# Layer C: the product of decay matrix and x as three 64 by 64 blocks per head on three tiles of TensorE

### Which function is being tuned?

```python
def body(S, inp):
    xc, bc, cc, dtc = inp
    acum = jnp.cumsum(dtc * A, axis=1)
    seg = acum[:, :, None] - acum[:, None, :]
    lm = jnp.exp(jnp.where(causal, seg, -jnp.inf))
    cb = jnp.einsum('btgn,bsgn->btsg', cc, bc)
    y = jnp.einsum('btsg,btsgh,bsgh,bsghp->btghp', cb, lm, dtc, xc)
    y = y + jnp.einsum('btgn,bghpn->btghp', cc, S) * jnp.exp(acum)[..., None]
    al = acum[:, -1]
    S = jnp.exp(al)[..., None, None] * S + jnp.einsum('bsgn,bsgh,bsghp->bghpn', bc, jnp.exp(al[:, None] - acum) * dtc, xc)
    return S, y
...
y = y + d_skip.astype(F32).reshape(G_C, HPG_C)[..., None] * xs
y = y.reshape(...) * jax.nn.silu(z.astype(F32)).reshape(...)
y = rms_norm(y, g_y.reshape(G_C, D_INNER_C // G_C)).reshape(B, L, D_INNER_C)
```

### Which lines change?

For units of 128 tokens, the one matmul per head over all 128 source and target tokens becomes three of 64 by 64: early sources to early targets, early sources to late targets, late sources to late targets; the block of late sources and early targets, which the causal mask makes zero, is not computed. The first two write the upper and lower partitions of one bank, the third writes the lower partitions of a second bank, which is the one that also holds `B_CB`. VectorE therefore adds two banks, the second over 64 partitions, and the matmuls that fill `B_CB` wait for `intra_used` where they waited for `cbm_made`. Units of 32 tokens keep the one matmul per head and get their one addition split in two by columns.

```diff
-            psum[0:2], psum[2], psum[3], psum[4], psum[5], psum[6], psum[7], psum[4], psum[3])
+            psum[0:2], psum[2], psum[3], psum[4], psum[5], psum[6], (psum[7], psum[5]), psum[4], psum[3])
...
                 done(dve, s["intra_full"], x)
-                V.tensor_tensor(yb[0:R, :], yb[0:R, :], B_INTRA[0:R, :], ALU.add).then_inc(s["intra_used"], 1)
+                if x.sample:
+                    cy(V.tensor_tensor(yb[0:R, 0:256], yb[0:R, 0:256], B_INTRA[0][0:R, 0:256], ALU.add))
+                    V.tensor_tensor(yb[0:R, 256:GW], yb[0:R, 256:GW], B_INTRA[0][0:R, 256:GW], ALU.add).then_inc(s["intra_used"], 1)
+                else:
+                    cy(V.tensor_tensor(yb[:, :], yb[:, :], B_INTRA[0][:, :], ALU.add))
+                    V.tensor_tensor(yb[PC:P, :], yb[PC:P, :], B_INTRA[1][PC:P, :], ALU.add).then_inc(s["intra_used"], 1)
...
-                done(pe, s["cbm_made"], prv)
+                done(pe, s["intra_used"], prv)
                 T(B_CB[0:R, 0:P], y[:, 0, off:off + R], c["ident"][:, :])
...
+                if alone(cur):
+                    done(pe, s["m_made"], cur)
+                    turned(prv)
+                pe.wait_ge(s["xdt_made"], 1)
                 done(pe, s["m_made"], cur)
-                if alone(cur):
-                    turned(prv)
                 done(pe, s["intra_used"], prv)
                 for n in range(HPG):
-                    ins = M(B_INTRA[0:R, n * PC:(n + 1) * PC], ed[0:R, n, 0:R], xdt[0:R, n * PC:(n + 1) * PC], start=True, stop=True)
+                    own = slice(n * PC, (n + 1) * PC)
+                    if cur.sample:
+                        ins = M(B_INTRA[0][0:R, own], ed[0:R, n, 0:R], xdt[0:R, own], start=True, stop=True)
+                        continue
+
+                    M(B_INTRA[0][0:PC, own], ed[0:PC, n, 0:PC], xdt[0:PC, own], start=True, stop=True)
+                    M(B_INTRA[0][PC:P, own], ed[0:PC, n, PC:P], xdt[0:PC, own], start=True, stop=True)
+                    ins = M(B_INTRA[1][PC:P, own], ed[PC:P, n, PC:P], xdt[PC:P, own], start=True, stop=True)
                 ins.then_inc(s["intra_full"], 1)
```

### What does the profiler show before the change?

The page is one execution under the profiler, slowest core; times in us unless marked ns, Lnnn a source line. Parts: engine busy times, 40 slices in busy tenths (PEclk is TensorE's granted clock), DMA queues, the critical chain, the costliest instruction groups (busy, mean ns, idle before and its releaser), DMA issues. The chain is left out here.

```text
span 2934.6 us, 43851 instructions
## 1 busy us (share of the span) xinstructions
PE 2751.4 (94%) x15882; PEld 2278.1 (78%) x15882; DVE 1716.7 (58%) x3940; ACT 1273.9 (43%) x2617; POOL 45.7 (2%) x165
## 2 busy tenths in 40 slices
PE   6999998799999995899999999899999999699999
PEld 3788886478888784688877888688877888478887
DVE  3344434545555554588887888877887788631111
ACT  4455554434444443244554545445454554421000
POOL 0000000100000000000000000000000000000000
PEclk9999999899999997899999999899999999699999
DMA  4222121432333324533334333433344332232321
GB/s 179 100 92 85 75 84 71 134 102 105 106 113 113 116 102 144 149 102 100 88 103 135 90 91 105 135 102 101 102 123 128 91 101 73 93 119 87 114 86 59
DMA packets 272054, 307.84 MB, mean 105 GB/s; under 512 B 49943, under 2 KB 206106, under 8 KB 269754
## 3 DMA queue, kind: packets, MB, share of 16 engines
q1 hardware_dynamic: 269938, 300.73, 32.2%
q10 hardware_dynamic: 1992, 5.48, 0.5%
HBM read 221.85 MB, written 84.30 MB: 104 GB/s over the span
## 5 line engine op out<-in xcount | busy, mean ns | idle before, releaser
L2203 PE MATMUL bank<-h_high,region 128*128 128x256 f32 (+1 forms) x3072 | 591.9, 293 | 7.6 <-DMA h_low<-h1T_low_d 7.6
L2203 PEld LDWEIGHTS bank<-h_high,region 128*128 128x128 f32 x3072 | 489.4, 191 | 45.3 <-issue 30.3
L2203 PE MATMUL bank<-h_low,region 128*128 128x256 f32 (+1 forms) x1536 | 437.2, 285 | 0.0
L2203 PEld LDWEIGHTS bank<-h_low,region 128*128 128x128 f32 x1536 | 292.7, 191 | 0.0
L2028 DVE SCALAR_TENSOR_TENSOR conv_acc<-u,convw,conv_acc 128x256 f32<-128x256 f32 (+1 forms) x576 | 247.1, 484 | 25.1 <-ACT conv_acc L1910 22.7
L2194 PE MATMUL bank<-wz_high,h_high 128*128 128x512 f32 (+1 forms) x544 | 224.4, 413 | 5.2 <-DVE region L2119 4.6
L2420 PE MATMUL bank<-region,yT_high 128*128 128x512 f32 (+1 forms) x544 | 212.5, 391 | 4.2 <-DVE yT_low L2386 4.2
L2194 PE MATMUL bank<-region,h_high 128*128 128x512 f32 (+1 forms) x544 | 216.3, 398 | 0.0
L2194 PE MATMUL bank<-wz_high,h_low 128*128 128x512 f32 (+1 forms) x544 | 216.1, 397 | 0.0
L2394 DVE TENSOR_TENSOR x_in<-x_in,bank 128x512 f32<-128x512 f32 (+1 forms) x34 | 23.3, 687 | 272.9 <-PE bank L2420 272.9
L1480 PE MATMUL bank<-region,h0T_high 128*128 128x512 f32 (+1 forms) x544 | 175.5, 404 | 4.1 <-DMA h0T_low<-h0T_low_d 4.1
(11 more groups left out here) (297 smaller groups left out, 5924.8 us busy)
## 6 DMA issues: line engine op xcount, KB each, us to landing
h_high<-h1T_high_d SPq DMA_DIRECT2D x64, 512.0 KB, 5.9
h_low<-h1T_low_d SPq DMA_DIRECT2D x64, 512.0 KB, 6.9
acb<-acT SPq DMA_DIRECT2D x64, 512.0 KB, 3.8
yT<-yT_t SPq DMA_DIRECT2D x64, 256.0 KB, 3.6
yT_in<-yT SPq DMA_DIRECT2D x16, 1024.0 KB, 5.3
xin<-in_x_prompt SPq DMA_DIRECT2D x16, 512.0 KB, 3.6
h0T_high_d<-hT_high SPq DMA_DIRECT2D x16, 512.0 KB, 2.6
h0T_low_d<-hT_low SPq DMA_DIRECT2D x16, 512.0 KB, 3.5
```

What stands on the lines that cost most here:

```text
L2203: ins = M(out, wt[:, k, col:col + P], y[h.par][:, k, h.h0:h.h0 + h.n], start=(k == 0 and p == 0), stop=(k == KT - 1 and p == 2))
```

### What were the times without the change?

| | before |
|---|---|
| median of 3 runs | 2938.34 us (2935.53 to 2944.42) |
| profiled execution, own time | 2936.54 us |
| its span in the profile | 2934.6 us |
| granted TensorE clock, mean | 0.965 of full speed |
| TensorE matmul busy | 2751.4 us (94%) |
| TensorE weight load busy | 2278.1 us (78%) |
| VectorE busy | 1716.7 us (58%) |
| ScalarE busy | 1273.9 us (43%) |

### What happened to the run time?

About level: a run takes 0.18% more time than it did.

The changed kernel took 2943.72 us (median of 12 runs, 2939.77 to 2946.64) against 2938.77 us for the kernel before (12 runs too): ratio 1.0018, 95% interval 1.0011 to 1.0026, so 5 us slower.

A forecast was written before the change was run, and what follows sets the result against it. The prediction took TensorE and VectorE to be about level in layer C, with TensorE hardly resting. It summed 2938 + 13 (decay product) + 3 (VectorE's addition) to about 2954 us, 8 times in 10 between 2924 and 3012 us.

The forecast's parts named there:

- VectorE's extra addition: Layer C: 0.68 us a unit, mostly absorbed in a wait except at changes of group; 0.05 us a unit, 3 us.
- a shorter product would be worth little: Layer C: the next gate product can hardly start earlier; its weight load waits for zs, 17.5 us in 24 waits.
- the product's price: Layer C's decay-matrix product: 1.9 us a unit, 0.2 more than before; 13 us over 64 units.
- a step of 72 ns: Decay product: each of 24 matmuls costs about 72 ns, the pass spacing on one small tile; 1.73 us together.
- 0.2 us for the change of shape: Decay product: estimated cost per unit of filling and emptying the array when the tile shape changes.
- two tiles side by side in layer A: Layer A's 64-row tiles: one pass per 59 ns, as if one tile's second pass ran beside the next's first.
- The predicted 16 us: Whole kernel: the two amounts added, 13 us for the decay product and 3 us for VectorE's addition.
- the forecast "slower": Whole kernel: the outcome given chance 0.55, against 0.30 for within 0.3% and 0.15 for faster.

### Why was the prediction wrong: the right path, the wrong price for the product?

- The main cause of the outcome is that the shorter product gains nothing in the 48 middle units, while VectorE's extra addition costs about 9 us outside them, around the changes of group. In a middle unit the next gate product (the matmuls of the gate z) waits for VectorE's `zs`, the operation that reads the gate's bank and so frees it. `zs` starts 6.17 us after the VectorE operation that takes up TensorE's transposes, both before and after the change (in the unit shown; 6.27 and 6.26 us in one from the middle of a group). The 48 middle units last 18.99 us on average in both kernels, although the product itself fell from 1.74 to 1.09 us. That a shorter product would be worth little was predicted, from the weight load's waits for `zs`.
- Two runs show that `zs` is what hides it. With `zs` moved up by four operations in the changed kernel, the time fell to 2908.65 us (ratio to the kernel before 0.9898, 0.9883 to 0.9913), and with the same move in the kernel before only to 2927.65 us (0.9963, 0.9949 to 0.9977). The whole change, product and extra addition together, is thus worth about 19 us, but only where `zs` doesn't hold the loop.
- The step that failed is the product's price. The prediction counted each of 24 matmuls as a step of 72 ns, added 0.2 us for the change of shape and so came to 1.9 us, longer than before, and 13 us on the end. In the changed kernel's trace the three tiles start together, 0.01 us apart, so that 48 passes make 16 rounds and not 24 steps: the second round starts 0.11 us behind the first, the other 14 follow every 0.06 us, 0.94 us from the first start to the last (1807.77 to 1808.71), and the state product starts 0.15 us later. The product takes 1.09 us.
- The trace of the kernel before could have told this. Its two tiles side by side in layer A, 8 passes in 0.71 us, were read as if the second pass of one ran beside the first of the next. In the trace the passes of the two tiles start in pairs, 0.01 us apart, at 113.61, 113.83, 113.94 and 114.05 us: rounds of both tiles, 0.11 us apart once under way. The 72 ns were a mean over four units of 32 tokens at different granted clocks. In the unit at 1219.64 us below, the granted clock was 1.00 (2.4 GHz) and the 16 passes came every 56 ns; in the one at 1556.43 us it was 0.50 (1.2 GHz), to which it had fallen after TensorE had waited 2.43 us for VectorE's convolution, and they came every 107 ns:

```profile
113.61 0.71 PE L772 MATMUL bank<-qz,ek 64*128 64x128 f32 x8
...
1219.64 1.08 PE L2275 MATMUL bank<-xdt,ed 32*32 32x64 f32 x16
...
1556.43 1.91 PE L2275 MATMUL bank<-xdt,ed 32*32 32x64 f32 x16
```

- The 0.2 us for the change of shape was an estimate that no row before the change showed. Its size was about right: the product takes some 0.15 us more than 16 rounds of 0.059 us, and from the last channel matmul to the product's first it is 0.21 us in the changed kernel (1807.56 to 1807.77) where the kernel before, in the unit shown, has 0.11 (1807.02 to 1807.13), another 0.10 us. The kernel before:

```profile
1807.02 0.28 PE L2203 MATMUL bank<-h_low,region 128*128 128x256 f32 x1
1807.13 1.90 PE L2275 MATMUL bank<-xdt,ed 128*128 128x64 f32 x16
```

- The Trainium skill, "TensorEngine Tiling (Array Packing)", Tiling Modes, says that different tiles can load weights and multiply in parallel, and that a change of the tiling mode drains the engine. The trace is in keeping with both: three matmuls start within 0.02 us, and the product's first starts 0.10 us later than in the kernel before; that a drain takes these 0.10 us is not shown.
- The Trainium skill, "TensorE: Matmul & The Clock Gate", The mechanism (under packing small matmuls), says that a weight load overlaps matmuls under way only where the row groups differ; a few lines before, it names the background weight buffer as another case. Here the first two tiles have the same rows, and the profile has the second tile's next weight load start at 1807.83, while the first tile's matmul of 1807.77 (0.27 us long) is under way; the measurement decides against the narrower sentence.

```profile
1807.83 0.13 PEld L2288 LDWEIGHTS bank<-xdt,ed 64*64 64x64 f32 x1
```

- VectorE's extra addition was predicted at 3 us in all, absorbed in the middle units and paid at the changes of group. The mechanism held and the size was too small: with a single addition the kernel took 2934.99 us, ratio 0.9988 (0.9979 to 0.9997) against 1.0018 (1.0011 to 1.0026) with both, so about 0.3%, 9 us. One place is seen in the unit in which VectorE makes weights for the next group, in the changed kernel's VectorE and TensorE timelines:

```profile
1837.09 0.68 DVE L2050 TENSOR_TENSOR yb<-yb,bank 128x512 f32<-128x512 f32 x1
1837.81 0.69 DVE L2051 TENSOR_TENSOR yb<-yb,bank 64x512 f32<-64x512 f32 x1
```

```profile
1843.78 0.63 PE L2238 MATMUL bank<-ident,yn 128*128 128x128 f32 x4 [2.45 <-ACT yn L1931]
1847.30 1.11 PE L2264 MATMUL bank<-ident,conv_acc 128*128 128x128 f32 x4 [2.90 <-DVE conv_acc L2038]
```

  In the same unit of the kernel with a single addition:

```profile
1844.19 0.63 PE L2233 MATMUL bank<-ident,yn 128*128 128x128 f32 x4 [1.70 <-ACT yn L1931]
1847.71 1.11 PE L2259 MATMUL bank<-ident,conv_acc 128*128 128x128 f32 x4 [2.89 <-DVE conv_acc L2038]
```

  `yn` is the normed `yb`, so the extra addition lies ahead of it: TensorE waits for it 2.45 us with two additions and 1.70 with one, while its next wait, for the convolution, stays at 2.9. The unit, from one start of `xdt` to the next, takes 25.56 us with two additions, 24.83 with one and 25.20 in the kernel before: here the addition's 0.7 us lengthen the unit. In the middle of a group the same 0.7 us only shorten VectorE's own wait for the transposes: the 24 waits from 1700 to 2300 us come to 61.0 us with one addition and 44.8 with two.
- So the measured 5 us are the addition's 9 us less about 3.5 us that the kernel with the shorter product and one addition gains on the kernel before (0.12%, 0.03 to 0.21%). The predicted 16 us had 13 from a product that in truth became shorter; that the forecast "slower" came true is luck as far as it rests on that term.
- What stays open: where these two amounts arise in full. Part of the gain is seen in the unit above, 25.20 to 24.83 us: VectorE's addition to the state waits there 0.29 us for the state product, which stands behind the decay product, in the kernel before (first line), and not at all in the kernel with the shorter product and one addition (second line):

```profile
1828.86 0.69 DVE L2109 TENSOR_TENSOR ST<-ST,bank 128x512 f32<-128x512 f32 x1 [0.29 <-PE bank L2280]
```

```profile
1830.20 0.68 DVE L2109 TENSOR_TENSOR ST<-ST,bank 128x512 f32<-128x512 f32 x1
```

  But over all 19 units outside the middle ones the profile with one addition shows no gain (403.9 against 402.7 us). For the addition these units give 4.7 us where the times give 9. Single units there differ by up to 1.9 us between profiles.

### What carries over to other kernels?

Before a step is made shorter, find the leg that ends last in its stretch: here the step lay beside a chain of another engine that ended later, and moving one operation up in that chain was worth 10 us alone and 29 with the change, while the change alone cost 5. Read such a wait from several units of a loop, not from one near its end. Price tiles that run side by side by rounds, one per pass, not by matmuls, and read the price of a pass at one granted clock, not as a mean over stretches at two.

### What was not expected of the hardware?

Three 64 by 64 fp32 matmuls on three tiles, two of them with the same rows and two with the same columns into different banks, come in rounds 0.06 us apart, one pass of each tile per round: 48 passes took 1.09 us to the start of the next product, where 16 passes on the whole array took 1.74 us. VectorE's addition of a bank over 64 partitions takes as long as over 128: 0.69 against 0.68 us.
